# Sorted experts on narrower columns, router choice in fewer steps, cross output tile by tile

### Which function is being tuned?

```python
D_MODEL, SEQ, DEPTH, D_FF, N_EXPERTS, TOP_K = 1024, 256, 2, 2816, 8, 2

# end of cross_attention
o = jnp.einsum('bhsm,bmhd->bshd', pr, v).reshape(B, S, 256)
return o @ wo                                  # added to x

def swiglu(x, wg, wu, wd):
    return (jax.nn.silu(x @ wg) * (x @ wu)) @ wd

def moe_swiglu(x, router, wg, wu, wd):         # x: RMSNorm of the stream
    logits = x @ router
    top_val, top_idx = lax.top_k(logits, TOP_K)
    weights = jax.nn.softmax(top_val, axis=-1)
    combine = jnp.sum(one_hot(top_idx, N_EXPERTS) * weights[..., None], axis=-2)
    out = jnp.zeros_like(x)
    for e in range(N_EXPERTS):
        out = out + combine[..., e:e + 1] * swiglu(x, wg[e], wu[e], wd[e])
    return out
```

### What was edited?

- The cross output runs over the row tiles outside and the two halves of the contraction inside, so that tile 0 is complete after half of the products. ScalarE takes the root of tile 0 before it squares tile 1, in the norms ahead of a feed-forward block.
- The router's choice treats both row tiles in one instruction where it can, and the counting products wait for the choice, not for the subtraction behind it.
- The two gathers of expert 0 move into its own code, behind the branch on its load, and go to two banks. The four turns of the row places and weights move from ahead of the branch to pair 0 of expert 0, and VectorE copies them in pair 1.
- In the sorted code the gather of a wide expert makes 96 columns and that of a narrow one 64, in place of 128, and the scatter of a narrow expert leaves out unit 1.
- The branches of the choice by load stand in another order.

```diff
+        def gather_bank(e, part):
+            return bank(2 if e == 0 and part else 3)
...
-                for kc in range(2):
-                    w = octet(l, O_CO + kc)
-                    for tt in range(TT):
+                for tt in range(TT):
+                    for kc in range(2):
+                        w = octet(l, O_CO + kc)
                         for nb in range(2):
                             m = mm(bank(2 * tt + nb), ca_oT[:, kc, tt * P:(tt + 1) * P],
                                    w[:, nb * 512:(nb + 1) * 512], kc == 0, kc == 1)
-                            if tt == 0 and nb == 0:
-                                first(m)
-                        if kc == 1:
-                            m.then_inc(cao_done, 1)
+                            first(m)
+                    m.then_inc(cao_done, 1)
...
-            def gather(e, part):
+            def gather(e, part, width=P):
                 pe.wait_ge(sel_ready, e + 1)
-                if e or part:
+                if e:
                     pe.wait_ge(gathered_c, 2 * e + part)
...
-                        m = mm(bank(3)[:, (kc % 4) * P:(kc % 4 + 1) * P], xn[:, tt, kc * P:(kc + 1) * P],
-                               sel[:, tt, :], tt == 0, tt == 1)
+                        m = mm(gather_bank(e, part)[:, (kc % 4) * P:(kc % 4) * P + width], xn[:, tt, kc * P:(kc + 1) * P],
+                               sel[:, tt, 0:width], tt == 0, tt == 1)
...
-            def scatter_low(e):
+            def scatter_low(e, units=(0, 1)):
...
-                    scatter(e, tt, (0, 1), tt == 1).then_inc(scattered, 1)
+                    scatter(e, tt, units, tt == 1).then_inc(scattered, 1)
-            def expert(e, units, quarter, own):
+            def expert(e, units, quarter, own, last_units=(0, 1), next_width=P):
+                if e == 0:
+                    for part in range(2):
+                        gather(0, part)
...
-                        scatter_low(e - 1)
+                        scatter_low(e - 1, last_units)
                     pair_turn(g, units, quarter)
+                    if p == 0 and e == 0:
+                        pe.wait_ge(rows_found, 1)
+                        for n, rows in enumerate((row_of, combine)):
+                            for tt in range(TT):
+                                m = turn(bank(3)[0:8, (2 * n + tt) * P:(2 * n + tt + 1) * P], rows[:, tt, :])
+                        m.then_inc(rows_turned, 1)
...
-                        gather(e + 1, p // (PAIRS - 1))
+                        gather(e + 1, p // (PAIRS - 1), next_width)
...
-                pe.wait_ge(top_diff, 1)
+                pe.wait_ge(experts_picked, 1)
...
-                for part in range(2):
-                    gather(0, part)
-                pe.wait_ge(rows_found, 1)
-                for n, rows in enumerate((row_of, combine)):
-                    for tt in range(TT):
-                        m = turn(bank(2)[0:8, (2 * n + tt) * P:(2 * n + tt + 1) * P], rows[:, tt, :])
-                m.then_inc(rows_turned, 1)
                 pe.wait_ge(load_ready, 1)
...
+                    wide = [True] + [RANK_AT[e] <= over for e in range(1, N_EXP)] + [False]
                     for e in range(1, N_EXP):
-                        wide = RANK_AT[e] <= over
-                        expert(e, 2 if wide else 1, wide, h_exp[:, e % 2])
+                        expert(e, 2 if wide[e] else 1, wide[e], h_exp[:, e % 2],
+                               (0, 1) if wide[e - 1] else (0,), 3 * P // 4 if wide[e + 1] else P // 2)
+                    scatter_low(N_EXP - 1, (0, 1) if wide[-2] else (0,))
...
# ScalarE, norm
-                for tt in range(TT):
-                    root(stat[:, tt:tt + 1])
+                    if k % 3 == 0:
+                        root(stat[:, tt:tt + 1])
+                for tt in range(TT):
+                    if k % 3:
+                        root(stat[:, tt:tt + 1])
...
# VectorE, router
-                for tt in range(TT):
-                    link(dve.max(top[:, tt, :], logit[:, tt, :]))
-                    link(dve.max_index(idx[:, :], top[:, tt, :], logit[:, tt, :]))
-                    link(dve.tensor_copy(topi[:, tt, :], idx[:, :]))
-                    one, two = (topi[:, tt, s:s + 1].broadcast_to([P, 8]) for s in (0, 1))
-                    tt_(picked[:, tt, 0:8], conc("iota", 0, 8), one, ALU.is_equal)
-                    link(tt_(pick[:, tt, :], conc("iota", 0, 8), two, ALU.is_equal))
-                    link(tt_(picked[:, tt, 0:8], picked[:, tt, 0:8], pick[:, tt, :], ALU.add))
+                dve.max(top[:, 0, :], logit[:, 0, :])
+                link(dve.max(top[:, 1, :], logit[:, 1, :]))
+                dve.max_index(idx[:, 0, :], top[:, 0, :], logit[:, 0, :])
+                link(dve.max_index(idx[:, 1, :], top[:, 1, :], logit[:, 1, :]))
+                link(dve.tensor_copy(topi, idx[:, :, :]))
+                one, two = (topi[:, :, s:s + 1].broadcast_to([P, TT, 8]) for s in (0, 1))
+                tt_(picked[:, :, 0:8], spread(conc("iota", 0, 8), 1, TT), one, ALU.is_equal)
+                link(tt_(pick, spread(conc("iota", 0, 8), 1, TT), two, ALU.is_equal))
+                tt_(picked[:, :, 0:8], picked[:, :, 0:8], pick, ALU.add).then_inc(experts_picked, 1)
...
                 tt_(row_of, place[:, :, 0:8], row_gap, ALU.add).then_inc(rows_found, 1)
-                dve.wait_ge(rows_turned, 1)
-                link(dve.tensor_copy(rowT[0:8, :], bank(2)[0:8, :]))
...
+                        if p == 1 and e == 0:
+                            dve.wait_ge(rows_turned, 1)
+                            link(dve.tensor_copy(rowT[0:8, :], bank(3)[0:8, :]))
```

More of the change, by code:

```diff
@@ L155, in trunk @@
         stat = sb("stat", [P, 64])
-        idx = sb("idx", [P, 8], U32)
+        idx = sb("idx", [P, TT, 8], U32)
         load_of = sb("load_of", [P, N_EXP + 1], I32)
@@ L476, in trunk @@
         top_diff = sem("top_differences")
+        experts_picked = sem("experts_picked")
         top_exp = sem("top_exp")
@@ L1314, in by_load @@
                     own = h_exp[:, e % 2]
-                    with pe.If(tokens < P + 1):
-                        with pe.If(tokens < 3 * P // 4 + 1):
-                            with pe.If(tokens > P // 2):
+                    with pe.If(tokens > P // 2):
+                        with pe.If(tokens < P + 1):
+                            with pe.If(tokens < 3 * P // 4 + 1):
                                 expert(e, 2, True, own)
                             with pe.Else():
-                                expert(e, 1, False, own)
+                                expert(e, 2, False, own)
                         with pe.Else():
-                            expert(e, 2, False, own)
+                            expert(e, 4, False, hT)
                     with pe.Else():
-                        expert(e, 4, False, hT)
+                        expert(e, 1, False, own)
                 def in_order(over):
+                    wide = [True] + [RANK_AT[e] <= over for e in range(1, N_EXP)] + [False]
                     for e in range(1, N_EXP):
-                        wide = RANK_AT[e] <= over
-                        expert(e, 2 if wide else 1, wide, h_exp[:, e % 2])
+                        expert(e, 2 if wide[e] else 1, wide[e], h_exp[:, e % 2],
+                               (0, 1) if wide[e - 1] else (0,), 3 * P // 4 if wide[e + 1] else P // 2)
+                    scatter_low(N_EXP - 1, (0, 1) if wide[-2] else (0,))
                 by_load(0)
@@ L1361, in moe @@
                         by_load(e)
-                scatter_low(N_EXP - 1)
+                    scatter_low(N_EXP - 1)
             def final(l):
@@ L2240, in copy_gathered @@
                     dve.wait_ge(gathered, 2 * e + part + 1)
-                    tt_(h_exp[:, e % 2, 4 * part:4 * part + 4], bank(3).rearrange("p (k t) -> p k t", k=4),
+                    tt_(h_exp[:, e % 2, 4 * part:4 * part + 4], gather_bank(e, part).rearrange("p (k t) -> p k t", k=4),
                         spread(parc(l, "norm_ffn", 4 * part, 4), 2, P), ALU.mult).then_inc(gathered_c, 1)
@@ L2256, in clear_rest @@
                     dve.memset(bank(1)[:, 0:256], 0.0).then_inc(rest_cleared, 1)
+                dve.wait_ge(experts_picked, 1)
                 dve.wait_ge(placed, 1)
```

### What does the profiler show before the change?

How to read it: one execution, slowest core, us unless ns; L and a number is a source line. 1 busy time by engine, 2 the same in 40 slices (tenths; PEclk the granted TensorE clock), 3 DMA queues, 4 the chain that set the end, 5 groups by cost and what they waited for, 6 DMA issues and landing times.

```text
span 1798.8 us, 31209 instructions
## 1 busy us (share of the span) xinstructions
PE 1679.0 (93%) x14036; PEld 1202.8 (67%) x14036; DVE 589.4 (33%) x1003; ACT 446.7 (25%) x766; POOL 0.2 (0%) x4
## 2 busy tenths in 40 slices
PE   7998989998999898989899869899999999999997
PEld 6577778876999876678788755455555555555553
DVE  2543236625555326133375122211221122112211
ACT  2401333335343322023243321111111111111112
POOL 0000000000000000000000000000000000000000
PEclk9999999998999999899999869999999999999999
DMA  8212323342455321132234529998999899989991
GB/s 330 106 37 106 109 103 128 147 161 102 184 183 204 141 107 70 71 141 78 99 127 157 208 85 392 416 361 320 415 416 398 325 414 417 408 330 414 416 410 69
DMA packets 60951, 409.29 MB, mean 228 GB/s; under 512 B 4369, under 2 KB 4753, under 8 KB 27921
## 3 DMA queue, kind: packets, MB, share of 16 engines
q1 hardware_dynamic: 60528, 405.94, 57.8%
q10 hardware_dynamic: 288, 1.31, 0.2%
HBM read 406.19 MB, written 1.05 MB: 226 GB/s over the span
## 4 chain that ended last, share of the span: by engine, by line
PE 83%; DVE 6%; DMA 5%; ACT 4%; issue 2%; SPq 0%; DVEq 0%; ACTq 0%
PE ps L595 81%; PE ps L616 3%; DMA pairs_last<-stream 2%; DMA ring<-stream 2%; DVE arena L1728 2%; DVE arena L1725 1%; ACT arena L1412 1%; DVE arena L2111 0%; ACT arena L1471 0%; DVE arena L1770 0%; DVE x L1728 0%; DVE arena L1852 0%; ACT arena L1497 0%; DMA par<-params 0%; DVE gate_up_w L1728 0%
## 5 line engine op out<-in xcount | busy, mean ns | idle before, releaser
L595 PE MATMUL ps<-ring,arena 128*32 128x128 f32 (+3 forms) x3504 | 333.3, 376 | 18.9 <-DVE arena L1852 7.0
L1728 DVE TENSOR_TENSOR arena<-arena,ps 128x512 f32<-128x512 f32 (+3 forms) x190 | 110.9, 584 | 690.3 <-ACT arena L1686 540.5
L595 PE MATMUL ps<-hT,ring 128*128 128x256 f32 x1216 | 284.4, 391 | 4.3 <-ACT arena L1471 3.8
L595 PEld LDWEIGHTS ps<-ring,arena 128*32 128x32 f32 (+1 forms) x3504 | 175.5, 127 | 143.1 <-issue 85.2
L595 PEld LDWEIGHTS ps<-hT,ring 128*128 128x128 f32 x1216 | 233.7, 196 | 47.0 <-ACT arena L1471 10.5
L595 PE MATMUL ps<-arena 64*64 64x64 f32 (+9 forms) x2184 | 170.5, 268 | 16.7 <-DVE arena L1728 4.7
L595 PE MATMUL ps<-h_parts,gate_up_w 128*128 128x256 f32 x1440 | 179.5, 285 | 5.8 <-DVE gate_up_w L1728 5.0
L595 PEld LDWEIGHTS ps<-h_parts,gate_up_w 128*128 128x128 f32 x1440 | 177.1, 192 | 9.8 <-issue 6.3
L595 PEld LDWEIGHTS ps<-arena 64*64 64x64 f32 (+4 forms) x2184 | 132.8, 154 | 47.5 <-issue 18.0
L595 PE MATMUL ps<-pairs_last,arena 128*64 128x256 f32 (+3 forms) x1600 | 155.3, 379 | 7.7 <-issue 4.0
L595 PE MATMUL ps<-pairs_first,arena 128*64 128x256 f32 (+3 forms) x1744 | 157.4, 369 | 0.4 <-DMA pairs_first<-stream 0.4
(11 more groups left out here) (245 smaller groups left out, 1217.9 us busy)
## 6 DMA issues: line engine op xcount, KB each, us to landing
ring<-stream SPq DMA_DIRECT2D x78, 1536.0 KB, 6.4
ring<-stream SPq DMA_DIRECT2D x44, 2048.0 KB, 14.0
pairs_last<-stream SPq DMA_DIRECT2D x22, 2048.0 KB, 13.1
pairs_first<-stream SPq DMA_DIRECT2D x22, 2048.0 KB, 13.8
ring<-stream SPq DMA_DIRECT2D x44, 1024.0 KB, 9.9
pairs_last<-stream SPq DMA_DIRECT2D x22, 1024.0 KB, 9.8
pairs_first<-stream SPq DMA_DIRECT2D x22, 1024.0 KB, 10.4
con<-consts SPq DMA_DIRECT2D x1, 2175.0 KB, 22.3
```

The source lines that it names most:

```text
L595: return pe.matmul(o, a, b, start=start, stop=stop, skip_group_check=True)
L1728: return dve.tensor_tensor(o, a, b, op)
```

### How fast was the old version?

| | us |
|---|---|
| median of 3 runs (1800.34 to 1801.6) | 1801.44 |
| the profiled execution, its own time | 1800.57 |
| its span | 1798.8 |
| PE busy | 1679.0 (93%) |
| DVE busy | 589.4 (33%) |
| ACT busy | 446.7 (25%) |
| share of the chain that ended last on PE | 83% |

### Faster or slower?

Change in run time: -1.3%.

The changed kernel took 1777.35 us (median of 4 runs, 1774.36 to 1778.33) against 1801.52 us for the kernel before beside it (4 runs, 1800.34 to 1803.78). The ratio is 0.9865, 95% interval 0.9839 to 0.9890, so about 24 us less, where 14.2 us were forecast; the time lies under the stated range. On another chip the same kernel took 1782.4 us and its ratio was 0.9891 (0.9850 to 0.9932).

A forecast was written before the change was run, and what follows sets the result against it. Serial TensorE-VectorE hand-over bounds the path ahead of expert 0, the weight stream narrow experts, TensorE wide ones; start 7.5, scatter 5.6, gather 0.3, norm and cross output 0.8 sum to 14.2 us, so 1787.2 us, range 1782 to 1793.

The forecast's parts named there:

- The start: Path ahead of expert 0 up to its first pair: shorter hand-over, merged router steps and earlier full clock save 7.5 us.
- merged router steps: Router ahead of expert 0: merging steps saves some 1 us, at 0.25 us for each index search.
- the hand-over: TensorE to VectorE ahead of expert 0: copy, places and turns, and part of VectorE's wait leave the path, about 4.5 us.
- the clock: Ahead of pair 0 of expert 0: a longer unbroken run of products may bring full clock, 1 to 3 us, counted 2.
- The scatter: Behind narrow experts 2, 4 and 6, in wide TensorE-bound pairs: half of 3.70 us goes, 1.85 us each, 5.6 us.
- The gather: Gathers in the sorted code: weight loads don't shrink with the columns, so narrower columns give 0.3 us in all.
- Cross output and norm: Norm in each of two layers: the earlier root brings about 0.4 us each, 0.8 us.
- The strongest way to the other side: Branch fetch eats the start's saving, shorter scatter uncovers silu and product: about 1800 us, no difference; within 0.2% 0.05.

### Why was the prediction right in direction and wrong in size?

The forecast was 14.2 us less, 1787.2 us in a range of 1782 to 1793. Measured were 1777.35 us against 1801.52 us (ratio 0.9865, 0.9839 to 0.9890), and on a second chip 1782.4 us (ratio 0.9891, 0.9850 to 0.9932). The first time lies 4.7 us under the range. The gain came mainly from three places: the start of expert 0, the order of the branches, and the shorter scatters.

**The missed step, 6.5 us.** The diff puts the branches of the choice by load in another order, and the forecast gave that no term. In the kernel before, expert 0, which is narrow here, has its code as the second of the four variants, and TensorE stood idle for 4.82 us between it and expert 1, then ran at a granted clock of 0.58. In the new order the narrow variant is the last block, directly ahead of the sorted code, and the idle stretch is gone. By the time of the same weight loads in the two traces this step gave 6.5 us: the 4.82 us, and 1.71 us of slower products. Two runs show that the order alone does it. With nothing but the new order in the kernel before, the stretch was gone, the step gave 6.5 us, and the time fell by about 9 us (ratio 0.9949, 0.9920 to 0.9977). With the old order in the changed kernel the stretch came back at 4.66 us, with a second one of 2.16 us behind the first products of expert 1, the same step lost 4.2 us against the kernel before, and the kernel took 1792.06 us on a chip where the kernel before took 1805.44 us (ratio 0.9919, 0.9885 to 0.9953). Without these 6.5 us the changed kernel would have stood, by estimate, at 1783.9 us, inside the range. The old chain of waits had a row of 4.82 us of issue at this place, and the forecast priced the branch only through its twin of 4.02 us ahead of expert 0.

That the stretch is the fetch of instructions after a jump fits but is not shown: the traces show that it comes and goes with the place of the block. The Trainium skill, "Runtime: NRT & Kernel Launch", section "Instruction fetch mechanics", says that instructions are fetched in blocks of 16 KiB in sequence, and that a taken branch out of the blocks at hand waits for a transfer. The trace agrees on the block: the instruction queue moved 1.88 MB in 115 packets, about 16 KB each. One such packet moved in the 7 us around the idle stretch (1142 to 1149 us), but one moved at the same place of the changed kernel too (1128 to 1135 us), where TensorE did not stop, so the packets don't settle it.

**The start, forecast 7.5 us, measured 8.7 us, of which 1.1 us belongs elsewhere.** The forecast was that the branch behind the counting, two gathers without a copy between, the turns out of the way and fewer router steps give 7.5 us. The traces show 9.1 us from the router's products to the end of the first pair, less 0.4 us for the turns inside it. Of the 9.1 us, 1.1 us are the router's products, 5.50 us in place of 6.64 us. They were as slow as before in the run with the old cross output and norm, so this piece comes with that part. Another 1.1 us are the merged router steps, where the forecast had 1. The remaining 6.9 us are the hand-over and the clock, forecast at 4.5 and 2: about 3.9 us of hand-over and idle time and 3.0 us of faster gathers and first pair. The steps came as described: 3.81 us of idle time stayed at the branch, the two gathers ran as one stretch of 6.35 us, and the full clock came during them, so that the first pair took 3.70 us in place of 5.52 us. With the gathers and turns put back ahead of the branch, the same stretch gained 2.4 us in place of 9, and the kernel took 1786.12 us beside 1805.44 us for the kernel before. That the sum fits so well is in part luck: with the old start and nothing but the branch order changed, the same stretch was 2.8 us shorter than before too, as the granted clock over the gathers was 0.77 in place of 0.50. All of the start counts because the weight queue stood idle up to the end of the first pair.

**The scatter, forecast 5.6 us.** Each of the three shorter scatters saved 1.72 us, 5.2 us together, where the forecast had 1.85 us each. With the full scatter put back, the same three places saved nothing. The rest of the expert stage hides part of it: behind waits of some 1.9 us at the ends of narrow experts, the same products ran 1.7 us faster in one trace and slower in another (granted clock 1.00 and 0.68), once even ahead of the first shortened scatter, in the same code. The times of whole kernels don't resolve it: with the full scatter alone put back, the ratio to before was 0.9868.

**The gather, forecast 0.3 us, measured 0.4 us.** No run took the narrower columns apart, but the traces show each gather. With 64 columns it took 1.95 us where it had taken 2.00 us, and with 96 columns 1.92 us in place of 1.95 us. The leads grow by 0.14 us in each pair of a wide and a narrow expert, three times, and by at most 0.01 us where only the branch order was changed. So narrower columns hardly pay, as was forecast.

**Cross output and norm, forecast 0.8 us: the size is left open.** TensorE's wait ahead of the turns of the norm fell from 3.57 to 2.60 us in each of two layers, 1.9 us together, where the forecast had 0.4 us each. The clock then gave and took: with the old order the router's products were 1.1 us slower and the gathers behind them some 1.0 us faster. With the old loop and the old roots the kernel took 1779.23 us, beside 1782.4 us for the changed one on the same chip, so whatever this part gives lies below the spread of the executions.

**The strongest way to the other side** was that the branch ahead of the gathers costs more fetch than the start saves. It did not: the idle stretch there was 4.02 us before and 3.81 us after. Nor did the turn of the hidden values have to wait behind the shorter scatter.

**How far single executions stand apart.** Up to 968 us the code differs only in one cross output and norm, and yet seven other traces stood between 7.9 us behind and 4.9 us ahead of the trace of before there, the changed kernel itself 4.9 us ahead once and 4.1 us behind once. In a stretch of 50 us with the same code the granted clock was 0.93 in one and 0.80 in the other. Behind that mark the changed kernel gained 18.4 us in one execution and 21.9 us in the other. The terms that the traces bear out, 6.5, 8.7, 5.2 and 0.4 us, make 20.8 us. The gain on the second chip was 20 us (1802.02 to 1782.4 us), and what the first chip shows beyond 20.8 us is less than single executions differ by. The remainder is not shown to be the change's; the main cause of the excess over the forecast is the branch order.

### What carries over to other kernels?

When a diff reorders branches, look up every idle stretch that the chain of waits calls "issue" near them: a variant that stands last in the code and runs on into what follows saved 6.5 us here, so that place is worth trying for the variant that is taken most. Where a branch can't be avoided, look at what runs right behind it: here the gathers behind the branch ran at a granted clock of 0.58, and the first pair then ran at the full one, in 3.70 us in place of 5.52 us. Divide a gain by marks that both traces share, and subtract the lead that stands at the last mark ahead of the change, since single executions of one kernel were 9 us apart there. Such marks don't take out the clock behind that point: compare the same stretch in several traces, as it differed by 2.8 us here in equal code.

### What did the runs show of the hardware that was not expected?

- An idle stretch costs more than its length: behind 4.82 us without products the granted clock was 0.58, and with the stretch gone the step gained 6.5 us. The chip went from its full 2.4 GHz level toward the 1.2 GHz one and back.
- A second idle stretch, 2.16 us, came 2 us behind the first one when the blocks stood in the old order in the changed kernel. In the kernel before, in the same order, there was only the first. Why is open.
- With equal code and an equally busy TensorE (47.3 and 47.7 us of 50), the granted clock was 0.93 in one execution and 0.80 in another.
- The same wait does not always cost the same clock. Behind 1.85 to 1.89 us without products, the same 32 instructions took 3.67 us in some traces (granted clock 1.00) and 5.36 us in others (0.68).
- On one chip 15 runs of the kernel before lay between 1795.77 and 1811.76 us, where on the first chip 4 lay between 1800.34 and 1803.78 us.
